# Scaling, adding and turning two softmaxes by products with diagonal matrices, in one step of a hybrid encoder

## The edit

The exponentials are no longer combined on DVE. DVE makes two diagonal matrices per unit instead, `diag[:, u % 2, s] = ident * rz[:, s]`, each of 128 by 128 (64 by 64 in tile 4). T then does, for each block of keys, two matrix products that are added in PSUM, with the block of `prob` as the stationary operand and the diagonal matrix as the moving one: the result is the transposed, scaled sum. `diag` has two buffers, and DVE waits for `T(u-2)` ahead of writing one. SBUF grows by 2 KB per partition for `diag`.

```diff
+    diag = r.put("diag", [P, 2, 2, P])
...
             if i < TILES - 1:
-                for k in range(i + 1):
-                    mm = pe.transpose(ps[:, b * BANK + k * P:b * BANK + (k + 1) * P],
-                                      prob[:, u % 2, 0, k * P:(k + 1) * P], ident[:, :])
+                spans = [(P, slice(k * P, (k + 1) * P), slice(k * P, (k + 1) * P)) for k in range(i + 1)]
+                both = [prob[:, u % 2, s] for s in range(2)]
             else:
...
+                spans = [(P, slice(k * P, (k + 1) * P), slice(k * rows, (k + 1) * rows)) for k in range(PAST // P)]
                 k = PAST // P
...
+                spans.append((rows, slice(PAST, NT), slice(k * rows, (k + 1) * rows)))
+                both = [probs[u % 2][0:rows, s] for s in range(2)]
+            for m, cols, to in spans:
+                for s in range(2):
+                    mm = pe.matmul(ps[0:m, b * BANK + to.start:b * BANK + to.stop], both[s][:, cols],
+                                   diag[0:rows, u % 2, s, 0:rows], start=s == 0, stop=s == 1)
             mm.then_inc(t_ready, 1)
...
-            step.done(ve.tensor_scalar(p2, p2, rz[:, 1:2], None, ALU.mult))
-            ve.scalar_tensor_tensor(p1, p1, rz[:, 0:1], p2, ALU.mult, ALU.add).then_inc(a_ready, 1)
+            if u >= 2:
+                ve.wait_ge(t_ready, u - 1)
+            for s in range(2):
+                ins = ve.tensor_scalar(diag[0:rows, u % 2, s, 0:rows], ident[0:rows, 0:rows], rz[:, s:s + 1], None, ALU.mult)
+            ins.then_inc(a_ready, 1)
```

More of the change, by code:

```diff
@@ L271, in encoder_layer @@
     ckv = r.put("ckv", [P, 2, PAST])
+    diag = r.put("diag", [P, 2, 2, P])
+    assert r.at <= nc.sbuf_usable_end
     r = Region(vtok_at)
@@ L766, in turn_probs @@
             if i < TILES - 1:
-                for k in range(i + 1):
-                    mm = pe.transpose(ps[:, b * BANK + k * P:b * BANK + (k + 1) * P],
-                                      prob[:, u % 2, 0, k * P:(k + 1) * P], ident[:, :])
-            else:
-                for k in range(PAST // P):
-                    pe.transpose(ps[:, b * BANK + k * rows:b * BANK + (k + 1) * rows],
-                                 probs[u % 2][0:rows, 0, k * P:(k + 1) * P], ident[0:rows, 0:rows])
+                spans = [(P, slice(k * P, (k + 1) * P), slice(k * P, (k + 1) * P)) for k in range(i + 1)]
+                both = [prob[:, u % 2, s] for s in range(2)]
+            else:
+                spans = [(P, slice(k * P, (k + 1) * P), slice(k * rows, (k + 1) * rows)) for k in range(PAST // P)]
                 k = PAST // P
-                mm = pe.transpose(ps[0:rows, b * BANK + k * rows:b * BANK + (k + 1) * rows],
-                                  probs[u % 2][0:rows, 0, PAST:NT], ident[0:rows, 0:rows])
+                spans.append((rows, slice(PAST, NT), slice(k * rows, (k + 1) * rows)))
[4 more added lines that the diff above has]
+                                   diag[0:rows, u % 2, s, 0:rows], start=s == 0, stop=s == 1)
             mm.then_inc(t_ready, 1)
@@ L1757, in combine @@
             rows = ROWS[i]
[L1758 to L1761, removed]
             rz = sm["pk"][0:rows, 0:2]
```

## The computation

```python
def block(qb, qpos):
    s = jnp.einsum('bqhd,bkhd->bhqk', qb, k) * (DA_DK ** -0.5)
    s = jnp.where(mask[None, None], s, -jnp.inf)
    p = jax.nn.softmax(s, axis=-1).reshape(b, DA_HEADS, 2, nq, s.shape[-1])
    a = p[:, :, 0] - lam * p[:, :, 1]                  # two softmaxes of a head, combined
    o = jnp.einsum('bhqk,bkhd->bqhd', a, vf)
    o = o * lax.rsqrt(jnp.mean(o * o, axis=-1, keepdims=True) + SUBLN_EPS)
    return (o * g_subln * (1.0 - lam_init)).astype(v.dtype)
```

## Where the time went without the edit

| | |
|---|---|
| median of 3 runs (lowest, highest) | 2387.95 us (2386.68, 2393.05) |
| the profiled execution: time, span of its records | 2389.49 us, 2387.7 us |
| busy, share of the span: PE, PEld, DVE, ACT, POOL | 93%, 71%, 65%, 30%, 48% |
| chain that ended last, by engine | PE 53%, DVE 33%, issue 5%, DMA 4%, ACT 3% |
| the attention stage, from its first score to the first product of the output projection | 485.70 to 668.44 us |

### Its profile

The page is one execution under the profiler, slowest core; times in us unless marked ns, Lnnn a source line. Parts: engine busy times, 40 slices in busy tenths (PEclk is TensorE's granted clock), DMA queues, the critical chain, the costliest instruction groups (busy, mean ns, idle before and its releaser), DMA issues.

```text
span 2387.7 us, 29974 instructions
## 1 busy us (share of the span) xinstructions
PE 2209.3 (93%) x10877; PEld 1704.9 (71%) x10877; DVE 1558.3 (65%) x2963; ACT 710.8 (30%) x1574; POOL 1153.7 (48%) x744
## 2 busy tenths in 40 slices
PE   6999999957799999989998999999699999999996
PEld 5899977734478879989998999999344444444442
DVE  3276663478731323999999999998355556555555
ACT  2244431067621311243344444444000001000001
POOL 8755454420024224265655777776244445454441
PEclk9999999957899999999999999999899999999998
DMA  6332324211223113166657999998999999999994
GB/s 239 136 106 104 111 86 143 78 62 36 75 96 135 54 36 138 45 228 172 176 174 245 356 361 362 366 353 312 369 360 381 382 384 381 366 385 370 374 380 165
DMA packets 220355, 541.97 MB, mean 227 GB/s; under 512 B 20288, under 2 KB 119424, under 8 KB 211264
## 3 DMA queue, kind: packets, MB, share of 16 engines
q1 hardware_dynamic: 113024, 243.30, 30.1%
q0 software_dynamic: 55424, 201.42, 22.2%
q10 hardware_dynamic: 51776, 95.52, 11.0%
HBM read 472.18 MB, written 67.67 MB: 226 GB/s over the span
## 4 chain that ended last, share of the span: by engine, by line
PE 53%; DVE 33%; issue 5%; DMA 4%; ACT 3%; SPq 2%; POOL 1%; ACTq 0%; DVEq 0%; POOLq 0%
PE ps L976 24%; PE ps L600 18%; DVE ring_u L1942 6%; PE ps L718 5%; DVE ps L1951 3%; DMA ge<-ge_scratch 3%; DVE hot L2106 2%; DVE hot L2104 2%; PE ps L579 2%; SPq L449 1%; DVE pickp L2023 1%; DVE pickf L2028 1%; DVE ssb L1927 1%; DVE chosen L2033 1%; PE ps L797 1%
## 5 line engine op out<-in xcount | busy, mean ns | idle before, releaser
L976 PE MATMUL ps<-vraw,gf 128*128 128x512 f32 x1536 | 665.0, 595 | 26.0 <-DVE gf L2120 16.1
L976 PEld LDWEIGHTS ps<-vraw,gf 128*128 128x128 f32 x1536 | 292.8, 191 | 397.7 <-issue 373.2
L509 POOL DMA_INDIRECT ring_u<-u_rows,place_of x192 | 235.6, 1227 | 414.3 <-DVE ring_u L1942 394.2
L490 POOL TENSOR_SCALAR wH<-raw 128x1024 fp32r<-128x1024 f32 x112 | 122.1, 1109 | 566.8 <-PE ps L600 413.8
L500 POOL TENSOR_TENSOR uL<-uraw,uH 128x1024 fp32r<-128x1024 f32 x128 | 307.9, 2416 | 131.2 <-ACT uH L1428 130.2
L928 PE MATMUL ps<-actH,uH 128*128 128x384 f32 x1024 | 347.7, 340 | 7.7 <-POOL uL L500 7.0
L928 PE MATMUL ps<-actL,uH 128*128 128x384 f32 x1024 | 343.2, 335 | 0.0
L928 PE MATMUL ps<-actH,uL 128*128 128x384 f32 x1024 | 343.1, 335 | 0.0
L1942 DVE SCALAR_TENSOR_TENSOR ring_u<-ring_u,xn 128x1024 f32<-128x1024 f32 x192 | 313.0, 1631 | 0.0
L600 PE MATMUL ps<-actH,wH 128*128 128x288 f32 (+1 forms) x960 | 287.7, 300 | 9.3 <-DVE actL L1586 9.3
L600 PE MATMUL ps<-actL,wH 128*128 128x288 f32 (+1 forms) x960 | 285.5, 297 | 0.0
(11 more groups left out here) (300 smaller groups left out, 3337.1 us busy)
## 6 DMA issues: line engine op xcount, KB each, us to landing
uraw<-wu SPq DMA_DIRECT2D x128, 512.0 KB, 4.6
vraw<-wv SPq DMA_DIRECT2D x128, 512.0 KB, 7.2
raw<-wts SPq DMA_DIRECT2D x56, 1024.0 KB, 4.9
ge_scratch<-ge ACTq DMA_DIRECT2D x128, 192.0 KB, 4.7
c_scratch<-cst ACTq DMA_DIRECT2D x12, 2048.0 KB, 10.1
cg<-c_scratch SPq DMA_DIRECT2D x32, 768.0 KB, 13.9
ge<-ge_scratch SPq DMA_DIRECT2D x128, 192.0 KB, 8.2
xres<-x ACTq DMA_DIRECT2D x2, 2048.0 KB, 11.9
```

What stands on the lines that cost most here:

```text
L490: pool.tensor_scalar(hi[:, cut], w[:, cut], 1.0, 1.0, ALU.mult, ALU.mult).then_inc(high_done, 1)
L509: pool.indirect_dma_start(out=ring_u[:, s % RING, :], out_offset=None, in_=a["u_rows"], in_offset=bass.IndirectOffsetOnAxis(ap=place_of[:, ...
L976: mm = pe.matmul(bank(2 * i + half), gf[:, q % GF_RING, i * P:(i + 1) * P], vraw[:, q % V_RING, half * CHUNK:(half + 1) * CHUNK], start=q ...
```

## A guess before measuring

A chain of waits through DVE, PE and ACT was taken as the bound. Tiles 0 to 4 at +1.0, +2.0, +2.4, +3.2, +2.4 and the last W at -1.0 gave +10.0 us, 2398.0; range 2385 to 2413.

## On the chip

The kernel needs nearly the same time, 0.34% more.

The changed kernel took 2398.75 us (median of 5 runs, 2397.44 to 2400.99), against 2387.95 (2386.68 to 2393.05): a ratio of 1.0034, 95% interval 1.0021 to 1.0047, which is 8 us, between 5 and 11. The medians are 10.8 us apart, inside that interval. The profiled execution, the slowest of the five, took 2400.99 us with a span of 2399.2; before it was 2389.49 and 2387.7. In it the first product of the output projection starts at 682.19 us in place of 668.37 (668.44 in the chain of waits), so the stage lost 13.8 us, and the first products of the last stage, the experts' second matrix, begin 13.8 later too (1698.1 against 1684.2). Their last ends only 11.5 later: 2.3 us were given back in that stage.

The account below looks back on a forecast made before the run.

Parts of the forecast that it names:

- The frame: Each half tile is a chain through DVE, PE and ACT holding two C and two T; C gets shorter, T longer.
- DVE's other work fits beside ACT: Half tile: two more M and C, `variance` and `scale_outputs` on DVE were taken to fit beside ACT.
- DVE as a bound: Rival: DVE's order limits the units, so its 18.4 us come off, less longer `merge` waits: -7.8, 2380.2 us; chance 0.08.
- T's price per instruction: Each product instruction of T on PE was put at 0.121 us at 2.4 GHz and 0.2175 at 1.2 GHz.
- Tile 3, the mis-sized term: Tile 3's two half tiles were forecast to lengthen by 1.6 us each, +3.2 in all.
- Two cases: Half tile of tile 3: +0.85 at 2.4 GHz throughout, +3.0 if PE leaves its idle time at 1.2 GHz.
- Tile 4, the other: Tile 4: no change at 2.4 GHz, one unit at 1.2 GHz becoming PE's and 2 to 3 us longer: +2.4.
- Tiles 1 and 2: Tile 1 was forecast at +2.0 us, half-way between two clocks, and tile 2 at +2.4.
- The tail: The last W, ahead of the output projection, may run faster with a busier PE ahead: -1.0 us.
- What was to be seen: Signs: C's passes at 2 x 0.29, longer T, DVE 18 us less busy, longer wait for O, tile 3 halves 20.5 to 22.5.
- rise for good: Rival: PE is granted 2.4 GHz everywhere, giving -3.3 us, 2384.6, no change; chance 0.25.
- stay low: Rival: PE stays at 1.2 GHz wherever it is there now and becomes the bound: about +27, 2415 us; chance 0.12.

Follow-up runs that it names:

- square of ratios: Four kernels against the kernel before: long C, short T 1; short C, short T 0.9963; long C, long T 1.0135; short C, long T 1.0034.
- moving O: Changed kernel with O placed ahead of T in PE's order in every fourth unit: 2387.4 us, ratio 0.9987.
- tile 4 as before: Changed kernel with tile 4 put back to combination on DVE and transposes on PE: 2395.65 us, ratio 1.0021.
- one product per block: Changed kernel with one product per block of keys in T, the second softmax left out: 2394.05 us, ratio 1.0019.
- without the table loads: Kernel before with a plain copy in place of ACT's square root, so its two table loads per half tile go: 2387.79 us, ratio 0.9996.
- DVE's relief by itself: Changed kernel with T transposing the first softmax alone, one transpose per block, second softmax and scaling left out: 2379.3 us, ratio 0.9963.
- T alone: Kernel before, DVE still combining, with T doing two products per block by the identity matrix: 2420.4 us, ratio 1.0135.
- changed kernel without the root: Changed kernel with a plain copy in place of ACT's square root: 2394.68 us, ratio 1.0023.

## Looking back

### Why the prediction was right, and where it was not

**The frame held: T is on the chain, and it weighs more than C.** The square of ratios shows both signs, and moving O shows T's last place. T was counted twice per half tile; the changed kernel's profile has it three times in tile 3, where the first ran slow, and the trace of tile 4 as before, with that T at full clock, has the two. How far T's price goes by its length stays open (one product per block). One part of the frame was too simple: "DVE's other work fits beside ACT" was wrong as a statement about slack: without the table loads the kernel before keeps its time, because DVE's order is just as long. DVE as a bound got 0.08, on the condition that ACT's part has over 1 us of slack. That condition was the wrong one: both loops hold at once, so ACT could lose 2.56 us without effect. C stands in both, four times in a half tile in DVE's and twice in ACT's; half of the 18.4 us is 9.2, and DVE's relief by itself gained 9. That the two agree is no test: in that trace the half tiles of tiles 1 to 4 are 0.5 to 2.4 us shorter, without that pattern. What made the rival fail as a forecast is, by the chain above, T: it closes DVE's loop as well, ahead of `merge`.

**Prices.** C's pair was put at 2 x 0.286 and is 0.48 in a row of the timeline, as the two passes overlap:

```profile
592.20 0.48 DVE L1776 TENSOR_SCALAR diag<-ident,small 128x128 f32<-128x128 f32 x2
```

Over 64 columns a pass is 0.243 (0.25 was taken). DVE's busy time fell by 18.3 us in the whole page (1558.3 to 1540.0; 18.4 forecast). T's price per instruction was 3% low at the high clock and 8% low at the low one.

**Tile 3, the mis-sized term: +5.6 in place of +3.2.** Two cases were priced, +0.85 and +3.0 per half, by the clock behind the gap, and I chose "nearer to the first, since PE has more to do around it". The profiled execution shows the second: 2.45 us of idle time, then 0.50, and +2.63 and +2.95. The mean clock of the tile did rise (0.82 to 0.90), but not in the T that counts. The trace of tile 4 as before shows the first in one half: 1.00 behind the same idle time, and 0.1 us more than before. So both cases happen, from one execution to the next, and 5.6 is the size of the term in one of them. "As it does now" was read from one T, the one at 589.35: of the four T of tile 3 that stand behind more than 2 us of idle time in the trace before, the other three ran at 0.96 to 1.00.

**Tile 4, the other: +5.6 in place of +2.4.** One unit at the low clock was allowed for, at 2 to 3 us. One is there, and it is 8.92 us against 5.30 and 5.43 of the low-clock units of before: 3.5 to 3.6 by itself. The second half is level, as forecast. How many units are slow again differs by trace: with T alone, and with O ahead of T, it was two.

**Tiles 1 and 2, +2.6 in place of +4.4:** the clock went to 0.75 in tile 1, the half-way that was assumed, and to 0.95 in tile 2, above it. The tail gained 1.6 in place of 1.0. So that the sum of +10.0 met +10.8 on the medians was in part luck: in the profiled execution the terms miss by +0.6, +2.4 and +3.2 on one side and by -0.6, -1.2 and -0.6 on the other, which makes 13.8; then 2.3 were given back behind the stage, and 0.7 lie between the profiled executions and the medians.

**What was to be seen**: within the attention stage the wait for O ahead of `merge` grew from 9.0 us in 7 waits to this (engine and line, what it waited for, us, times, longest):

```profile
DVE sat L1805 <- PE ps L810: 17.9, 9, 2.9
```

The half tiles of tile 3, forecast at 20.5 to 22.5, are 22.28 and 22.62 in this trace; the clock is above 0.50 in tiles 0 and 1. The clock did not rise for good (0.81 in tile 4, as before), nor did it stay low in tiles 1 and 2.

### What to carry to other kernels

Work moved from a busy engine to an idle one must be priced where it now stands, not by busy shares: here 18 us left the engine at 88% and the kernel became slower, because the other engine's new work stood ahead of what everybody waits for, in some traces behind a gap and at half its clock. How often that happens is not to be read from one trace: the same T behind the same gap took 3.78 us in one and 2.05 in another. Two loops of nearly equal length hide each other: the chain of waits shows one, and taking out time that stands in one alone gives nothing, so an edit that leaves that work out is a cheap test, and the idle times of each engine in the timeline are a cheaper one. Before a lengthened step is given up, look at what stands behind it in the same queue: moving O ahead of T turned this change in tiles 0 to 3 from a loss of some 5 us into a gain of some 5, the latter near the limit of what these runs can tell.

### What the runs showed of the hardware

Two independent DVE passes over 128 x 128 have records of 0.29 us each but take 0.48 as a pair. An FP32 product with a 64 x 64 moving operand is hardly cheaper than with 128 x 128: 2.30 us for 20 instructions, 0.115 each, against 0.125, and 0.21 each (4.21 for 20) at the clock of 0.50, against 0.236. Behind equal idle times (2.45, 2.45 and 2.46 us) the same 16 instructions ran at a granted clock of 0.50 in the trace of the changed kernel and at 1.00 in those of tile 4 as before and of the changed kernel without the root. Ten executions of one kernel (one product per block) spread over 20 us, and the profiled one was the fastest by 9: such a trace shows how a half tile runs, not what the median is made of.
